# A decoder step on eight cores: the sample row's attention sums move from TensorE to VectorE

### Which function is being tuned?

```
def cross_attention(h, mk, mv, p):
    q = (h @ p['wq_x']).reshape(B, L, XA_HEADS, XA_HD)
    s = jnp.einsum('blhd,bmhd->bhlm', q, mk) * (XA_HD ** -0.5)
    pr = jax.nn.softmax(s, axis=-1)
    o = jnp.einsum('bhlm,bmhd->blhd', pr, mv).reshape(B, L, D_MODEL)
    return o @ p['wo_x']
```

### What was edited?

For the sample's row DVE now multiplies the keys with the query in place, per partition: `weighted_sum` forms, over the four channel blocks, the sum of key block times that partition's query value, so that 128 x 256 numbers are left, and PE adds the 128 partitions with one matmul whose weights are a column of ones. The values go the same way, with two terms of 128 x 512 and the softmax weights. The wait for the cache loads moves from PE to DVE, and PE waits for a new semaphore, `own_parts_summed`.

```
         def pe_scores(pe, h):
...
-            pe.wait_ge(S(f"cache_loaded{h % 2}"), 32 * (h // 2 + 1))
...
-            for rows, keys in (((0, NOWN), k_all[:, 4 * h:4 * h + 4, :]), ((NOWN, TO), k_own[h % 2])):
-                for d in range(4):
-                    last = nc.tensor.matmul(mp[rows[0]:rows[1], 2, c0:c0 + NM], q_t[:, 4 * h + d, rows[0]:rows[1]], keys[:, d, :],
-                                            start=(d == 0), stop=(d == 3))
-            last.then_inc(S("a_scores"), 1)
+            for d in range(4):
+                nc.tensor.matmul(mp[0:NOWN, 2, c0:c0 + NM], q_t[:, 4 * h + d, 0:NOWN], k_all[:, 4 * h + d, :], start=(d == 0), stop=(d == 3))
+            pe.wait_ge(S("own_parts_summed"), 2 * h + 1)
+            nc.tensor.matmul(mp[NOWN:TO, 2, c0:c0 + NM], ones[:, 0:1], k_own[h % 2][:, 0, :], start=True, stop=True).then_inc(S("a_scores"), 1)
         def pe_values(pe, h):
...
+            for m in range(2):
+                nc.tensor.matmul(gp[0:NOWN, h % 2, 1, :], p_t[h % 2][:, m, 0:NOWN], v_all[:, m, h * CW:(h + 1) * CW], start=(m == 0), stop=(m == 1))
+            pe.wait_ge(S("own_parts_summed"), 2 * h + 2)
+            nc.tensor.matmul(gp[NOWN:TO, h % 2, 1, :], ones[:, 0:1], v_own[h % 2][:, 0, :], start=True, stop=True).then_inc(S("a_out"), 1)
+        def weighted_sum(dve, lane, terms, weights):
+            total = terms[0]
+            lane.done(nc.vector.tensor_scalar(total, total, weights[0], None, ALU.mult))
+            for term, w in zip(terms[1:-1], weights[1:-1]):
+                lane.done(nc.vector.scalar_tensor_tensor(out=total, in0=term, scalar=w, in1=total, op0=ALU.mult, op1=ALU.add))
+            nc.vector.scalar_tensor_tensor(out=total, in0=terms[-1], scalar=weights[-1], in1=total,
+                                           op0=ALU.mult, op1=ALU.add).then_inc(S("own_parts_summed"), 1)
         def dve_turn(dve, lane, kind, c):
             if kind == "q":
                 dve.wait_ge(S("turn_hi"), group_id[g] + 1)
                 nc.vector.tensor_copy(q_t[:, 4 * c + 2:4 * c + 4, :], b[:, 2:4, :]).then_inc(S("turn_lo"), 1)
+                dve.wait_ge(S("turn_lo"), group_id[g] + 1)
+                dve.wait_ge(S(f"cache_loaded{c % 2}"), 32 * (c // 2 + 1))
+                weighted_sum(dve, lane, [k_own[c % 2][:, d, :] for d in range(4)], [q_t[:, 4 * c + d, NOWN:TO] for d in range(4)])
                 return
         def dve_task(dve, lane, what, i):
             if what == "probs":
...
                 V.tensor_copy(p_t[i % 2], mp[:, 3, 0:2 * TO].rearrange("p (m t) -> p m t", m=2)).then_inc(S("a_pt"), 1)
+                dve.wait_ge(S("a_pt"), i + 1)
+                weighted_sum(dve, lane, [v_own[i % 2][:, m, :] for m in range(2)], [p_t[i % 2][:, m, NOWN:TO] for m in range(2)])
```

More of the change, by code:

```diff
@@ L2006, in act_trunk, with dve_turn @@
             act.wait_ge(S("d_stored"), 32)
-        def dve_turn(dve, kind, c):
+        def weighted_sum(dve, lane, terms, weights):
[5 more added lines that the diff above has]
+                                           op0=ALU.mult, op1=ALU.add).then_inc(S("own_parts_summed"), 1)
+        def dve_turn(dve, lane, kind, c):
             g = (kind, c)
@@ L2045, in dve_task @@
             if what.startswith("turn"):
-                dve_turn(dve, what[-1], i)
+                dve_turn(dve, lane, what[-1], i)
             if what.startswith("residual"):
```

### What does the profiler show before the change?

How to read it: one execution, slowest core, us unless ns; L and a number is a source line. 1 busy time by engine, 2 the same in 40 slices (tenths; PEclk the granted TensorE clock), 3 DMA queues, 4 the chain that set the end, 5 groups by cost and what they waited for, 6 DMA issues and landing times.

```text
span 1336.9 us, 23096 instructions; the slowest of 8 cores (1305.5 to 1336.9 us)
## 1 busy us (share of the span) xinstructions
PE 1240.9 (93%) x9396; PEld 938.3 (70%) x9396; DVE 862.6 (65%) x1417; ACT 624.0 (47%) x784; POOL 3.1 (0%) x10
## 2 busy tenths in 40 slices
PE   6999999999989899999999868889999999999997
PEld 5999998899979899988886433445555555444544
DVE  4893334434454666656656755549899888777886
ACT  5501112214340333333334545447788777666765
POOL 0000000000000000000000000000000000000000
PEclk9887889999999899999999989999999999999999
DMA  8835445434187644444458899749999999999996
GB/s 267 268 112 178 154 144 160 137 104 143 48 275 203 181 147 127 140 129 142 131 175 279 232 329 335 249 154 306 335 334 328 331 338 332 328 333 339 333 333 228
DMA packets 101945, 305.56 MB, mean 229 GB/s; under 512 B 13128, under 2 KB 30024, under 8 KB 101196
## 3 DMA queue, kind: packets, MB, share of 16 engines
q1 hardware_dynamic: 80080, 277.61, 63.7%
q10 hardware_dynamic: 21760, 26.48, 6.5%
HBM read 294.72 MB, written 9.33 MB: 227 GB/s over the span
## 4 chain that ended last, share of the span: by engine, by line
PE 61%; DMA 26%; DVE 6%; ACT 4%; issue 2%; SPq 1%; ACTq 0%; DVEq 0%
PE gp L2168 15%; PE gp L1878 13%; DMA raw<-in_w_down 10%; PE gp L2183 7%; DMA work<-in_w_up 6%; DMA raw<-in_w_in 4%; DVE lo L378 4%; PE mp L1195 4%; PE gp L1178 4%; PE gp L1195 3%; PE mp L1178 3%; ACT hi L2082 3%; DMA work<-in_w_q 3%; DMA work<-in_w_down 2%; PE mp L1364 2%
## 5 line engine op out<-in xcount | busy, mean ns | idle before, releaser
L2082 ACT ACTIVATE hi<-raw 128x1024 fp32r<-128x1024 f32 x214 | 225.8, 1058 | 370.3 <-DMA raw<-in_w_in 102.2
L378 DVE TENSOR_TENSOR lo<-work,hi 128x1024 fp32r<-128x1024 f32 x236 | 286.3, 1224 | 93.9 <-ACT hi L2082 89.9
L378 DVE TENSOR_TENSOR lo<-raw,hi 128x1024 fp32r<-128x1024 f32 x214 | 259.8, 1220 | 66.8 <-ACT hi L2082 64.7
L2082 ACT ACTIVATE hi<-work 128x1024 fp32r<-128x1024 f32 x236 | 248.7, 1058 | 110.1 <-DMA work<-in_w_down 35.0
L1878 PE MATMUL gp<-hi,own_parts 128*65 128x512 f32 x832 | 268.1, 404 | 17.8 <-DVE lo L378 14.2
L2168 PE MATMUL gp<-x_parts,hi 128*128 128x260 f32 x1088 | 209.2, 294 | 0.0
L1878 PEld LDWEIGHTS gp<-hi,own_parts 128*65 128x65 f32 x832 | 109.6, 139 | 103.1 <-issue 22.0
L2168 PEld LDWEIGHTS gp<-x_parts,hi 128*128 128x128 f32 x1088 | 178.7, 202 | 2.2 <-issue 1.3
L1878 PE MATMUL gp<-hi,hidden_parts 128*65 128x512 f32 x512 | 163.6, 401 | 11.9 <-DVE lo L378 10.8
L1878 PE MATMUL gp<-lo,own_parts 128*65 128x512 f32 x416 | 166.6, 400 | 0.0
L2168 PE MATMUL gp<-x_parts,lo 128*128 128x260 f32 x544 | 158.9, 292 | 0.0
(11 more groups left out here) (361 smaller groups left out, 1570.5 us busy)
## 6 DMA issues: line engine op xcount, KB each, us to landing
raw<-in_w_in SPq DMA_DIRECT2D x88, 512.0 KB, 5.0
work<-in_w_up SPq DMA_DIRECT2D x86, 512.0 KB, 13.6
work<-in_w_down SPq DMA_DIRECT2D x86, 512.0 KB, 16.3
raw<-in_w_up SPq DMA_DIRECT2D x42, 512.0 KB, 14.3
raw<-in_w_down SPq DMA_DIRECT2D x42, 512.0 KB, 16.4
raw<-in_w_k SPq DMA_DIRECT2D x32, 512.0 KB, 4.3
raw<-in_w_v SPq DMA_DIRECT2D x32, 512.0 KB, 3.7
work<-in_w_out SPq DMA_DIRECT2D x22, 512.0 KB, 5.5
```

The lines of the kernel that those rows point to most:

```text
L378: nc.vector.tensor_tensor(lo[:, u % RING, :], raw_slot(u), hi[:, u % RING, :].bitcast(F32), ALU.subtract).then_inc(lo_made, 1)
L2082: nc.scalar.activation(hi[:, u % RING, :], raw_slot(u), ACT.Copy).then_inc(hi_ready, 1)
```

### How fast was the old version?

| what | value |
|---|---|
| median of three runs | 1344.21 us |
| the profiled execution's own time | 1338.71 us |
| its span (slowest core, core 2) | 1336.9 us |
| spans of the eight cores | 1305.5 to 1336.9 us |
| PE, DVE, ACT busy | 93%, 65%, 47% of the span |

### Did it help?

The kernel now needs 0.68% less time.

| | before | after |
|---|---|---|
| median | 1344.21 us | 1334.79 us |
| runs, lowest to highest | 7, 1339.81 to 1364.01 | 7, 1330.65 to 1376.82 |
| the profiled execution's own time | 1338.71 us | 1337.80 us |
| its span | 1336.9 us, core 2 | 1335.9 us, core 7 |
| spans of the eight cores | 1305.5 to 1336.9 us | 1303.4 to 1335.9 us |

The ratio is 0.9932, with a 95% interval of 0.9911 to 0.9952: faster by 6.5 to 12.0 us. The forecast was 1335.1 us. The two profiled executions, however, differ by 0.9 us only, so the medians alone don't settle whether the working holds. (An execution in which the cores of one die ran at a lower clock than the others, or that took over 1.5% longer than the fastest, as the highest of either kernel did, is left out of the ratios.)

A forecast was written before the change was run, and what follows sets the result against it. The prediction took TensorE to pace the attention, with idle transfer time before the saturated weight loads. Scores 1.35 plus values 0.93 us a head gave 9.1 for four: 1344.2 - 9.1 = 1335.1 us, range 1330.5 to 1341.0.

The forecast's parts named there:

- The path: Attention, 810 to 906 us: PE sets the pace; the edited score and value lines hold 15.5% and 15.6% of the chain.
- the saturated stretch begins sooner and keeps its length: Weight loads, 906 to 1300 us: start earlier with PE's gain, moving the end, while under 27 us is won.
- The first rival: Weight loads behind the attention: PE's gain ends as waiting and the time stays at 1344.2 us; chance 0.07.
- The sum: PE in the attention: scores win 1.35 us and values 0.93, 2.28 a head, 9.1 for four heads.
- DVE's prices: DVE's sums: SCALAR_TENSOR_TENSOR 0.479 us at 256 columns, bounded by 0.421 and 0.76; keys' sum 1.91 us, values' 1.3.
- the wait: PE before the scores' matmul with the ones: waits 0.05 us for DVE's keys' sum; none at the values.
- What the sums push back: DVE in a head: `lo` comes 1.9 and 1.3 us later, row maximum 0.66 us late; costed at nothing.
- the cover: Weights ready at 862.54 us while PE is busy with two units until 862.95: 0.41 us left.
- the second rival: Late row maximum reaches the values: each head loses 0.66 us, 6.5 won, 1337.7 us; includes dear sums, 1339.2; chance 0.12.
- The moved wait: DVE's wait for cache loads: issued some 27 us ahead, landing in 13.5 us, 24.6 at most; no wait.
- the slots: SP's weight-load slots, freed by `lo`: some up to 1.9 us later, where transfers have 27 us to spare.
- The clock rival: PE's two idle times a head grow towards 2.6 us, clock falls: 12.6 us lost against 9.1 won, 1347.7; chance 0.04.

The follow-up runs named there:

- no sums: The changed kernel without both DVE sums and the waits for them, PE's instructions kept: 1332.11 us against 1337.48 for the kernel before, ratio 0.9938.
- shorter: Without DVE's sums, prompt scores with one of four channel blocks, values with one of two token blocks: 1326.18 us against 1337.48 for the kernel before, ratio 0.9894.
- sums twice: The changed kernel with the body of `weighted_sum` run two times over the same terms: 1340.74 us against 1337.48 for the kernel before, ratio 1.0033.
- steps first: The changed kernel with DVE's query and weight copies, sums and row maximum ahead of `lo`, ACT's query copy ahead of the split: 1320.36 us against 1341.14 before, ratio 0.9861.

### Why the prediction came true, and where it was off

**The path.** That PE sets the pace in the attention held: a PE instruction less is time less (no sums, shorter), and DVE's extra work costs next to nothing until it passes PE's prompt part (sums twice).

**From the stage to the end.** The step "the saturated stretch begins sooner and keeps its length" can't be seen in the first pair of profiles, where that stretch took 5.1 us more. On one chip it held: 448.7 us before and 449.3 after, and 448.4 to 450.4 in every other kernel, with the stage anywhere from 64 to 87 us. The prediction had set its sum against the first profile of before, whose rest of 445.5 us was never seen again: the profiled execution was to take 1329.6 us and took 1337.80. That the medians came as close as they did is in part luck. The first rival, a gain hidden behind the weights, falls with steps first, where 18.0 us of the stage came out as 17.7 ± 2.8.

**The sum: the term that was mis-sized is PE's.** The scores were to win 1.35 us a head and won 1.24: their start to the next unit's start took 861.27 - 857.61 = 3.66 us before and takes 2.42 now. The values were to win 0.93 and won 0.86: 866.97 to 870.63 before, 3.66 us, and 2.80 now. That is 2.10 us a head and 8.4 in four, against 9.1; the stage, as a mean over all cores, shows 8.6 to 9.0, and the median of the cores in the first pair of profiles 8.3 (81.45 to 73.15). The prices of 0.233 and 0.467 us were the length of a group divided by its instructions, and a group's printed length of 3.73 reaches 0.07 us past the start of the next instruction. By starts alone they are 0.229 and 0.458: six of the first are 1.37 us instead of 1.40, two of the second 0.92 instead of 0.93. The rest is that the shorter group costs more than its share of the long one. The pair with the ones takes 0.52 us to the next unit (856.24 to 856.76), where two shares of 0.229 are 0.46, and the values' six instructions take 2.80, where six shares of 0.458 are 2.75. So the size was off by about 0.7 us of 9.1, and the median's agreement with 1335.1 to 0.3 us is closer than the measurement can tell: its interval is 5.5 us wide.

**DVE's prices and the wait.** The keys' sum was put at 1.91 us and took 1.91; the values' sum at 1.3 and took 1.27. The wait was put at 0.05 us and was 0.06. The row of L849, the same operation with a scalar per partition, was the right one: 0.479 there, 0.484 here, and neither end of the range. The Trainium skill ("VectorE: DVE Perf Modes", the side-by-side of where the cycles go) led to an estimated 0.43 us for it, and the row of a plain fp32 TENSOR_TENSOR, 0.421, lies beside that. With a scalar per partition the operation took 0.484 us at 256 columns, 0.05 more than the estimate, and 0.751 at 512, where the same working gives an estimated 0.70. The measurement decides.

**What the sums push back.** The row maximum stands directly behind `lo`, at 857.24. The scores end at 856.83 (856.24 + 0.59), so it stands 0.41 us behind them; the forecast had 0.70 (860.69 against 859.99). The normalised weights are ready at 859.08 (858.73 + 0.35), 0.53 us before PE turns them; 0.41 was forecast. The turn of the weights on PE follows the start of the scores by 5.27 us with the sums (854.34 to 859.61), in its place behind two units of back-to-back matmuls, and the idle time ahead of the values is 1.16 as before. So the cover held, and the second rival, the late row maximum, did not come about.

**The moved wait and the slots.** DVE never waited for the cache. The values' cache loads on core 7 landed as follows, and SP waited for `lo` in 815 to 905 us like this, in one line each, of the views of the tile and of the waits:

```profile
DMA to landing us min/median/max: 10.6/13.7/25.1
```

```profile
SPq L373 <- DVE lo L378: 75.7, 36, 4.4
```

Both are close to the earlier trace rows: 13.5 us and 74.8 us.

**The clock rival.** In the first profile of the change no matmul of the second to fourth head ran at half speed on any core, and the idle times of the heads shown stayed at 1.08 and 1.16 us, so the change did not bring this rival about. What the rival is made of is at work, though. Ahead of the scores of the first head PE is idle for longer, and some cores then run them at half speed, before and after alike. Here are core 6 and core 1 of before, and core 0 of after:

```profile
799.01 5.37 PE L1815 MATMUL mp<-work 128*64 128x256 f32 x16 [2.32 <-issue]
```

```profile
784.13 3.73 PE L1815 MATMUL mp<-work 128*64 128x256 f32 x16 [2.37 <-issue]
```

```profile
782.93 3.02 PE L1813 MATMUL mp<-work 128*64 128x256 f32 x8 [2.08 <-issue]
```

Behind 2.32 us of idle time the 16 instructions took 5.37 us, and behind 2.37 us 3.73: the length of the idle time alone does not decide. One or two of the eight cores do this in each profile of the two kernels. Idle time and clock of the first head are where the cores of a profile differ (81.3 to 84.0 us of the stage in the first profile of before), so the stage's 8.6 to 9.0 is no finer than an estimated half microsecond. In sums twice, where 1.94 us of waiting were added inside the heads, a fall cost 1.53 us, and the prediction had priced one at 1.57. The Trainium skill's rule for this rival ("TensorE: Matmul & The Clock Gate", Part 1: the throttled clock is the default, activity releases it) fits these rows, and made no difference between the two kernels.

**The range.** 1330.5 to 1341.0 held the median. The chance of "faster by over 0.5%" was short of certain, and the runs show why: the three comparisons of this kernel give 0.9932, 0.9969 and 0.9919, and the middle one alone would have read as no change.

### What carries over to other kernels?

Where an engine paces a stage while transfers have room there, work moved to an idle engine is worth what the pacing engine stops doing, at the price from one start to the next start, provided the new result is there when the pacing engine gets to it: here the rows that can be done without it go first and cover 1.91 us of DVE work but for 0.06. If it comes late, the wait is not the whole price: behind 1.94 us of waiting TensorE's clock fell in over a third of the heads. Look for the cheaper gain beside it too: two short idle times a head, gone once the copies stood ahead of a background operation and not behind it, were worth as much as the whole change. And when the time is that of the slowest of eight cores, read the stage over all cores and a second profile of the kernel before on the same chip before explaining a few microseconds.

### What was not expected of the hardware?

The same stretch, 1000 to 1100 us, in three executions; first the changed kernel's first profile (core 7), then the kernel before again (core 7), then the change again (core 0). Columns as in the windows above.

```profile
1000.00:1100.00 100.00, 100.00 (x403) 59.24 (x402) 82.38 (x78) 72.22 (x79) 0.00 (x0) 0.81 1.00 329
```

```profile
1000.00:1100.00 100.00, 96.87 (x431) 54.25 (x430) 86.32 (x82) 75.75 (x83) 0.00 (x0) 1.00 1.00 329
```

```profile
1000.00:1100.00 100.00, 93.37 (x410) 52.35 (x409) 82.26 (x79) 72.16 (x79) 0.00 (x0) 0.98 1.00 327
```

In the first PE is granted 0.81 of full clock and is busy all the time; in the others it is granted 0.98 to 1.00 and is busy for 93 to 97%. The DMA engines move the same 327 to 329 GB/s in all three, so a fifth of the clock costs little here: the whole rest took 452.1 us on core 7 in the first, and 448.3 to 450.8 on the cores of the third. The value 0.81 is neither of the two levels, 1.2 and 2.4 GHz, nor a mix of them: each slice of 10 us of the first row has 0.81. The Trainium skill ("TensorE: Matmul & The Clock Gate", Part 1) tells of a peak-current limit that holds a die at 13/16 of full clock, and says to budget that for all-core matmul work. The level agrees with the row, 0.81. That it must be budgeted does not: in the other two rows the same all-core work ran at 0.98 to 1.00. Nor did a whole die stand at it: in the execution of the first row, cores 0 to 7 had 0.89, 0.89, 0.94, 0.94, 0.84, 0.84, 0.81 and 0.81 in this window, alike in pairs. In all seven executions of the changed kernel of the first table, cores 4 to 7 were granted under 0.95 in the mean over the span; in the two later sets of the same kernel every core had over 0.95 in each execution that the ratio uses. So in the first table it held for the whole set and was no matter of a single execution; what decides it was not tried.

The DMA rate in the saturated stretch differs by about 1% between executions (331 GB/s in the first profile of before, 327 to 329 in these), and over 393 us at share 1.00 that is some 4 us, about what separates the first profile of before (445.5 us) from all the others. From 920 to 1290 us all eight cores of that profile moved 332 to 334 GB/s, and the means over the cores of the other eleven profiles are 328 to 330. No run changed the rate alone, so that it is the cause is not shown.
